# A fused decoder block on eight cores: gate buffer stored in halves, first attention head gated and loaded in two parts, modulation in two halves

**Trace summary.** The page is one execution under the profiler, slowest core; times in us unless marked ns, Lnnn a source line. Parts: engine busy times, 40 slices in busy tenths (PEclk is TensorE's granted clock), DMA queues, the critical chain, the costliest instruction groups (busy, mean ns, idle before and its releaser), DMA issues.

```text
span 1851.6 us, 38049 instructions; the slowest of 8 cores (1834.9 to 1851.6 us)
## 1 busy us (share of the span) xinstructions
PE 1655.4 (89%) x13888; PEld 1178.2 (64%) x13982; DVE 960.8 (52%) x1770; ACT 1024.4 (55%) x1157; POOL 602.5 (33%) x545
## 2 busy tenths in 40 slices
PE   0689889889886799999999999988879999999999
PEld 0445545545554588778777887754447888886444
DVE  3565545545553444544454444234667888886111
ACT  0345445445443498989999899842345555553000
POOL 0344334334333203518448000023223444442000
PEclk9999889999898799999999999999999999999999
DMA  9983444443534503215134022634573544452342
GB/s 248 181 180 105 120 115 121 124 104 106 135 103 94 155 2 115 63 43 143 47 98 120 2 54 56 129 104 116 155 150 41 63 59 52 55 66 61 111 114 91
DMA packets 163757, 185.21 MB, mean 100 GB/s; under 512 B 64180, under 2 KB 126132, under 8 KB 160824
## 3 DMA queue, kind: packets, MB, share of 16 engines
q1 hardware_dynamic: 104088, 152.75, 29.4%
q0 software_dynamic: 59488, 30.02, 13.3%
HBM read 168.59 MB, written 44.14 MB: 115 GB/s over the span
## 4 chain that ended last, share of the span: by engine, by line
PE 61%; DVE 14%; POOL 7%; issue 7%; DMA 6%; ACT 4%; SPq 1%; DVEq 0%; POOLq 0%; ACTq 0%
PE psum L1610 16%; PE psum L944 13%; PE psum L980 12%; PE psum L1645 8%; POOL arena L726 6%; DVE arena L647 6%; DMA SGS<-arena 3%; PE psum L1345 2%; DVE arena L655 2%; ACT arena L1053 2%; DMA arena<-ada_w 2%; DVE arena L633 2%; PE psum L1386 2%; PE psum L431 2%; PE psum L1388 1%
## 5 line engine op out<-in xcount | busy, mean ns | idle before, releaser
L1053 ACT ACTIVATE arena<-psum 128x1536 bf16<-128x1536 f32 (+1 forms) x392 | 528.2, 1434 | 52.2 <-PE psum L944 20.4
L944 PE MATMUL psum<-arena 96*128 96x256 bf16 (+1 forms) x2304 | 313.7, 272 | 11.8 <-ACT arena L1053 9.4
L1610 PE MATMUL psum<-arena 128*128 128x258 bf16 x2816 | 313.9, 274 | 8.3 <-ACT arena L1407 5.2
L980 PE MATMUL psum<-arena 128*128 128x256 bf16 (+1 forms) x2304 | 314.9, 272 | 4.0 <-issue 2.7
L441 PE MATMUL psum<-arena 128*128 128x512 bf16 x1250 | 297.3, 386 | 18.8 <-DVE arena L647 8.6
L1610 PEld LDWEIGHTS psum<-arena 128*128 128x128 bf16 x2816 | 275.9, 98 | 45.6 <-issue 8.6
L944 PEld LDWEIGHTS psum<-arena 96*128 96x128 bf16 x2304 | 203.3, 97 | 85.5 <-issue 52.3
L980 PEld LDWEIGHTS psum<-arena 128*128 128x128 bf16 x2304 | 221.1, 98 | 34.3 <-issue 6.3
L441 PEld LDWEIGHTS psum<-arena 128*128 128x128 bf16 x1312 | 126.2, 99 | 165.4 <-issue 37.4
L1656 ACT ACTIVATE arena<-psum,arena 128x512 f32<-128x512 f32 x176 | 136.3, 776 | 142.3 <-PE psum L1610 142.2
L1103 DVE RECIPROCAL arena<-psum 64x256 f32<-64x256 f32 (+1 forms) x72 | 114.4, 1588 | 86.3 <-PE psum L980 85.5
(11 more groups left out here) (138 smaller groups left out, 1676.0 us busy)
## 6 DMA issues: line engine op xcount, KB each, us to landing
arena<-xw SPq DMA_DIRECT2D x64, 512.0 KB, 4.3
arena<-ada_w SPq DMA_DIRECT2D x32, 512.0 KB, 3.9
arena<-wup POOLq DMA_DIRECT2D x44, 256.0 KB, 5.2
arena<-ada_w SPq DMA_DIRECT2D x8, 1024.0 KB, 24.3
arena<-w_in POOLq DMA_DIRECT2D x8, 1024.0 KB, 44.5
VS<-arena SPq DMA_DIRECT2D x16, 512.0 KB, 5.5
KS<-arena SPq DMA_DIRECT2D x16, 512.0 KB, 5.3
SGS<-arena SPq DMA_DIRECT2D x8, 1024.0 KB, 9.8
```

What stands on the lines that cost most here:

```text
L944: mm = e.matmul(bank(3 * sp + i, nq, off=o), lhsT=Kaug[hb_][0:96, kt * 128:(kt + 1) * 128], rhs=Qaug[hb_][0:96, s * 256 + q0:s * 256 + q0 ...
L980: mm = e.matmul(bank(out_bank(slot), nq, off=q0), lhsT=Vaug[hb_][:, 2 * n + ktl, :], rhs=pf[:, 512 * i + o:512 * i + o + nq], start=first ...
L1053: e.activation(out=pf[:, lo:n], in_=psum[:, sp * 1536 + lo:sp * 1536 + n], func=AF.Exp).then_inc(ex_s, 1)
L1610: mm = e.matmul(bank(step_pair[j] * 2 + i, 258), lhsT=W[:, k, which * 128:(which + 1) * 128], rhs=h2T[:, k, 2 * st_ + i, :], start=k == 0, ...
```

**Timings so far.**

| what | us |
|---|---|
| time, median of 3 runs | 1849.73 (1849.47 to 1971.01) |
| time of the profiled execution | 1853.12 |
| its span, slowest core (6) | 1851.6 |
| spans of the eight cores | 1834.9 to 1851.6 |
| mean granted TensorE clock, core 6 | 0.969 |

**Computes.**

```python
mod = c_act @ ada_w[l] + ada_b[l]
shift1, scale1, gate1, shift2, scale2, gate2 = [m[:, None, :] for m in jnp.split(mod, 6, axis=-1)]
h = rms_norm(x, norm1_g[l]) * (1 + scale1) + shift1
z = h @ w_in[l]
q, k, v, p, g_attn, g_pool = jnp.split(z, split_at, axis=-1)
q = rms_norm(heads(q), q_norm_g[l])
k = rms_norm(heads(k), k_norm_g[l])
attn = moba_attention(q, k, heads(v), rel_bias)
...
merged = (jax.nn.sigmoid(g_attn) * (attn @ w_branch_attn[l])
          + jax.nn.sigmoid(g_pool) * (pool @ w_branch_pool[l]))
x = x + gate1 * (merged @ w_out[l])
...
# in moba_attention:
k_mean = jnp.mean(k_blocks.astype(jnp.float32), axis=3).astype(k.dtype)
gate = jnp.einsum('bhsd,bhnd->bhsn', q, k_mean).astype(jnp.float32)
gate = jnp.where(past[None, None], gate, -jnp.inf)
_, sel = lax.top_k(gate, k_sel)          # k_sel = 3; own block is always attended
```

**Change tried.**

- `sgst` is stored in two halves of 8 columns, each with its own semaphore; each half is overwritten once its own store is done.
- `ada_w` is loaded and multiplied in two halves of columns, the sums of the first half go to TensorE ahead of the first transpose, and the loads of `Wkv` start later.
- k is transposed by a matmul with an identity that has a column of ones beside it, into float32 in two banks; ScalarE copies the ones' column (`ksum`) and the transposed keys apart.
- Own tiles 62 and 63 come before tiles 58 to 61. The first head's q, its keys and values of tiles 0 to 55 and the means of blocks 0 to 27 are loaded in the last steps, its query tiles 0 to 13 are gated before the last gates and 14 to 16 under them, and the rest of the keys and values is loaded after.
- Two small tables are loaded earlier, and the bias table is corrected head by head instead of for all heads ahead of attention.
- In steps without gates VectorE makes h and scales the next x ahead of multiplying the norm in; in the others the order stays.

```diff
+        idones = G([130], BF16)
+        ident_bf = idones[:, 0:128]
...
+        ksum = GM([64, 4], F32)
...
-        order = list(range(16)) + [64, 65] + list(range(16, 64))
+        order = list(range(16)) + [64, 65] + list(range(16, 58)) + [62, 63] + list(range(58, 62))
         NPOS = len(order)
         own = lambda wt: wt < 64 and wt % 8 >= 6
-        RING = (1, 2, 5, 3)
+        kv_first = [min((wt for wt in range(4 * g, 4 * g + 4)), key=order.index) for g in range(16)]
+        kv_last = [max((wt for wt in range(4 * g, 4 * g + 4)), key=order.index) for g in range(16)]
+        RING = (1, 2, 6, 3)
...
+        gates_after = lambda pos: gate_step[pos] if pos < NPOS else gate_tail[0:2] if pos == NPOS else gate_tail[2:]
...
+        def sync_gates(e, sl, half):
+            e.wait_ge(sg_s, sg_no[sl, 8 * half + 6] + 1)
+            e.dma_start(out=SGS_v[:, 8 * half:8 * half + 8, sl * 256:(sl + 1) * 256], in_=sgst[:, 8 * half:8 * half + 8]).then_inc(sgs_out[half], 16)
+
         def sync_proj(e):
             e.dma_start(out=cT, in_=cT_d).then_inc(cT_in, 16)
-            for kt in range(8):
...
+            for i in range(16):
+                half, kt = i // 8, i % 8
+                e.dma_start(out=adaw[kt][:, half * 1024:(half + 1) * 1024], in_=adaw_v[kt, :, half * 1024:(half + 1) * 1024]).then_inc((adaw2_in if half else adaw_in)[kt], 16)
...
+                if i in (8, 14, 15):
+                    sync_x(e, (8, 14, 15).index(i))
...
+                if pos == NPOS - 4:
+                    for i, (dst, src) in enumerate(((validb, validb_d), (notown, notown_d))):
+                        e.dma_start(out=dst, in_=src).then_inc(tab_in[i], 16)
...
-                        elif gt == 14:
-                            e.wait_ge(sg_s, sg_no[sl, 14] + 1)
-                            e.dma_start(out=SGS_v[:, :, sl * 256:(sl + 1) * 256], in_=sgst).then_inc(sgs_out, 16)
...
+                        elif gt % 8 == 6:
+                            sync_gates(e, sl, gt // 8)
+                if pos == NPOS - 1:
+                    sync_first_head(e)
+                if pos == NPOS:
+                    e.wait_ge(mm_s, last_grp[NPOS - 1] + 1)
+                    for i, (dst, src) in enumerate(((Tnear[:, 0], traw_d[:, 0]), (cmask, cmask_d), (rb31, rb31_d))):
+                        e.dma_start(out=dst, in_=src).then_inc(tab_in[2], 16)
+
+        def sync_first_head(e):
+            for i in range(2):
+                e.wait_ge(qst_out[i], 64)
+            e.wait_ge(qsth_out, 16)
+            e.dma_start(out=Qaug0[0:64, 0:QT], in_=QS[0]).then_inc(qa_in[0], 16)
+            sync_kmean(e, 0)
+            for i in range(2):
+                e.wait_ge(kst_out[i], 112)
+            e.dma_start(out=Kaug0[0:64, 0:56 * 128], in_=KS[0, :, 0:56 * 128]).then_inc(ka_in[0], 16)
+            for i in range(2):
+                e.wait_ge(vst_out[i], 112)
+            e.wait_ge(hb_s, NPOS)
+            e.dma_start(out=Vld[:, 0:56 * 64], in_=VS[0, :, 0:56 * 64]).then_inc(vld_in, 16)
...
+        def sync_kmean(e, i):
+            b0, b1 = ((0, 28), (28, 32))[i]
+            kmT4 = kmeanT[0:64].rearrange("p (hp two) b -> p hp two b", two=2)
+            e.wait_ge(kmp_s, i + 1)
+            if i:
+                e.wait_ge(gate1_s, 1)
+            e.dma_start(out=kmT4[:, :, 0, b0:b1], in_=kmp[i][0:64]).then_inc(kmt_in, 16)
+            e.dma_start(out=kmT4[:, :, 1, b0:b1], in_=kmp[i][64:128]).then_inc(kmt_in, 16)
...
             if kind == "k":
-                wt = order[pos]
                 for hp in range(4):
-                    e.matmul(psum[:, 6 * 512 + hp * 64 + wt: 6 * 512 + hp * 64 + wt + 1], lhsT=src[:, hp * 128:(hp + 1) * 128], rhs=onesb[:, 0:1],
-                             start=True, stop=True)
-            for hp in range(4):
-                tr = e.transpose(bank16(4)[:, hp * 128:(hp + 1) * 128], src[:, hp * 128:(hp + 1) * 128], ident_bf)
+                    tr = e.matmul(bank(4 + hp // 2, 129, off=hp % 2 * 129), lhsT=src[:, hp * 128:(hp + 1) * 128], rhs=idones[:, 0:129],
+                                  start=True, stop=True)
+            else:
+                for hp in range(4):
+                    tr = e.transpose(bank16(4)[:, hp * 128:(hp + 1) * 128], src[:, hp * 128:(hp + 1) * 128], ident_bf)
...
+            tensor_mod(e, 0)
             tensor_tr_h(e, 0)
-            tensor_mod(e)
+            tensor_mod(e, 1)
...
-                if pos < NPOS:
-                    for sl, gt in gate_step[pos]:
-                        if sl == 0 and gt % 4 == 0:
-                            e.wait_ge(Wg_in[gt // 4], 16)
-                        tensor_gates(e, sl, gt)
+                if pos == NPOS:
+                    tensor_gate1_first(e, 0)
+                for sl, gt in gates_after(pos):
+                    if sl == 0 and gt % 4 == 0:
+                        e.wait_ge(Wg_in[gt // 4], 16)
+                    tensor_gates(e, sl, gt)
+                    if (sl, gt) == (7, 10):
+                        tensor_gate1_first(e, 1)
                 if 1 <= pos <= NPOS and has_q(pos - 1):
                     tensor_tr_kq(e, "q", pos - 1)
...
+            kv = psum[:, 4 * 512:6 * 512].rearrange("p (b x) -> p b x", b=2)[:, :, 0:258].rearrange("p b (two t) -> p b two t", t=129)
+            e.copy(ksum[:, wt, :].rearrange("p (b two) -> p b two", two=2), kv[:, :, :, 128])
+            e.activation(out=Kst[gk_][:, :, tlk * 128:(tlk + 1) * 128].rearrange("p (b two) t -> p b two t", two=2), in_=kv[:, :, :, 0:128],
                          func=AF.Copy, scale=gkcol).then_inc(ct_s, 1)
 
...
-            if gt == 0 and sl >= 1:
-                e.wait_ge(sgs_out, 16 * sl)
+            if gt % 8 == 0 and sl >= 1:
+                e.wait_ge(sgs_out[gt // 8], 16 * sl)
             e.activation(out=sgst[:, gt:gt + 2, :], in_=bank(zb).rearrange("p (u t) -> p u t", t=256), func=AF.Sigmoid).then_inc(sg_s, 1)
...
+        def scalar_kmean(e, i):
+            e.wait_ge(km1_s, i + 1)
+            e.activation(out=kmp[i], in_=kms[i], func=AF.Copy, scale=gk256).then_inc(kmp_s, 1)
...
+                ac, aw = aacc0[:, half * 1024:(half + 1) * 1024], adaw[kt][:, half * 1024:(half + 1) * 1024]
...
+                    e.scalar_tensor_tensor(out=ac, in0=aw, scalar=cact[:, kt:kt + 1], in1=ac, op0=ALU.mult, op1=ALU.add).then_inc(mod0_s, 1)
+                if i == 14:
+                    vector_xscale(e, 0)
...
+                if pos == order.index(55) + 6:
+                    vector_kmean(e, 0)
+                gates = any(gate_step[p] for p in (pos - 1, pos) if 0 <= p < NPOS)
+                if not gates and pos + 1 < NPOS:
+                    vector_hT(e, pos + 1)
+                    vector_xscale(e, pos + 3)
                 if pos >= 1:
                     if has_q(pos - 1):
                         vector_nmul(e, "q", pos - 1)
                     else:
                         vector_nmul(e, "k", pos - 1)
-                if pos + 1 < NPOS:
+                if gates and pos + 1 < NPOS:
                     vector_hT(e, pos + 1)
-                if pos + 3 < NPOS:
+                if gates and pos + 3 < NPOS:
...
+        def vector_kmean(e, i):
+            b0, b1 = ((0, 28), (28, 32))[i]
+            ksv = ksum[:, 2 * b0:2 * b1, :].rearrange("p (b two) h -> p h b two", two=2)
+            e.wait_ge(ct_s, ct_no["k", order.index(55 if i == 0 else 61)] + 1)
+            e.tensor_tensor(out=kms[i], in0=ksv[:, :, :, 0], in1=ksv[:, :, :, 1], op=ALU.add).then_inc(km1_s, 1)
...
         def gpsimd_mod(e):
-            for i in range(2):
-                e.dma_start(out=Wkv[:, :, i * 512:(i + 1) * 512], in_=win_v[:, :, 512 + i * 512:1024 + i * 512]).then_inc(Wkv_in[i], 16)
-            e.wait_ge(const_s, 5)
+            e.wait_ge(const_s, 6)
             e.affine_select(out=identf, in_=identf, pattern=[[-1, 128]], compare_op=ALU.is_equal, fill=0.0, base=0,
                             channel_multiplier=1).then_inc(idsel_s, 1)
-            for pos in range(4):
+            e.wait_ge(mod0_s, 9)
+            e.dma_start(out=Wkv[:, :, 0:512], in_=win_v[:, :, 512:1024]).then_inc(Wkv_in[0], 16)
+            gpsimd_xrs(e, 0)
+            e.wait_ge(mod0_s, 14)
+            e.dma_start(out=Wkv[:, :, 512:1024], in_=win_v[:, :, 1024:1536]).then_inc(Wkv_in[1], 16)
+            for pos in range(1, 4):
                 gpsimd_xrs(e, pos)
-            e.wait_ge(mod0_s, 8)
+            e.wait_ge(mod0_s, 16)
+            e.wait_ge(ident_s, 1)
+            e.memset(Qaug0[0:64, QT:QP], 0.0).then_inc(qz_s, 1)
+            e.wait_ge(qz_s, 1)
+            e.memset(Qaug0[64:96, :], 0.0).then_inc(qz_s, 1)
+            e.wait_ge(qz_s, 2)
+            e.memset(Mf, 0.0).then_inc(qz_s, 1)
+            e.wait_ge(qz_s, 3)
...
         def sync_attention(e):
-            e.wait_ge(kmp_s, 1)
-            kmT4 = kmeanT[0:64].rearrange("p (hp two) b -> p hp two b", two=2)
-            e.dma_start(out=kmT4[:, :, 0, :], in_=kmp[0:64]).then_inc(kmt_in, 16)
```

(144 more changed lines are left out.)

141 lines of the change are left out of this document (54 added, 87 removed).

**Effect.** The edit saved 4.1% of the run time.

The changed kernel takes 1774.46 us (median of 4 runs, lowest 1772.79), the kernel before 1849.6 us in the same comparison: the ratio is 0.9591, with a 95% interval of 0.9573 to 0.9609, or 75 us less. One of its four runs, and some runs of every kernel here, had a lower granted clock on the cores of one die and took several per cent longer (1952.54 us this one); ratios, intervals and profiles leave such runs out. The profiled execution took 1772.79 us; its slowest core is now core 3.

A forecast was written before the change was run, and what follows sets the result against it. TensorE was taken to bound the projection stage, interrupted by stalls, and transfers the start. Terms: 34.7 + 10 + 19 + 2 + 3 - 2 + 6 + 3 = 76 us, so 1774 us, range 1755 to 1802.

The forecast's parts named there:

- the gate stage: Projection stage with gates: 34.7 us of stalls go, 10 us of slow matmuls after them, 6 us from key sums.
- the start: Until 120 us: bound by transfers, no bytes go away, so the halved modulation gives only some 3 us.
- The main cause: Projection stage: storing the gate buffer in halves removes TensorE's 34.7 us of waits behind the q copy on ScalarE.
- slow matmuls after the stalls: Projection stage: the clock is low after each of five stalls, estimated 2 us each, 10 us in all.
- The key sums: Key transposes: summing inside the transpose saves 0.08 us or a little more on each of 64 tiles, 6 us.
- The norm order: VectorE's order in projection steps without gates: touches few steps, gives nothing.
- The hand-over: Projections to attention: about 19 us of idle go with gating matmuls ahead and the first head's inputs loaded earlier.
- the end of the gates: End of gates to first scores: shortens by 2 us, as the table correction and half of VectorE's chain move away.
- faster first scores: Start of attention: slow first scores, 1.35 us for six, speed up for some 3 us.
- new waits: Hand-over to attention: 2 us taken back for waits that the change adds.
- The opposite case: Extra ScalarE copy and SyncE queue delay k and q copies: about 1825 us, or 1855 if store stalls move.

**Why the prediction was right in its sum, and where its terms were wrong.**

The prediction was 1774 us (range 1755 to 1802), measured were 1774.46 us. That the two agree so closely is luck: the gate stage was forecast some 10 us too high, the start 15 us too low, and a loss of 6.6 us in attention was not foreseen.

**The main cause, right.** More than half of the 75 us comes from the gate buffer. ScalarE waited for the store of the whole buffer before it could write the next slice's first gates; behind it in its queue stood the copy of q, and TensorE waited for that copy 31.0 us on the mean of the cores (28.1 to 34.0 us between 125 and 580 us). With the store in halves alone the kernel before fell by 39 us (1852.75 to 1813.61 us), the stage with gates by 39.4 us of the 41.2 us that it lost in the changed kernel, and the wait vanished from the list. The prediction put 34.7 us of idle time, read on the slowest core, and an estimated 10 us for slow matmuls after the stalls. By that run it is 30.2 us less idle time of TensorE and 9.2 us less busy time, with the clock granted at 0.50 for about 4 us of the stage where it had been about 40 us: a 10 us slice that had a granted clock of 0.56 before has 1.00 after. That mechanism was right, and its size 5 us too high. On the gate of the clock, the Trainium skill, TensorE: Matmul & The Clock Gate, section Part 1: The HAM clock gate, says that the array's full rate has to be earned by activity; these slices agree, 0.56 after a stall and 1.00 without one.

**The key sums, mis-sized.** The prediction gave the ones' column inside the key transposes 6 us over 64 tiles, from 0.08 us or a little more for the four small matmuls of a tile. The work did go, at that price: beside the halves, TensorE's busy time in the gate stage fell by 4.4 us, 0.08 us for each of its 54 key tiles. But the stage is only 1.8 us shorter than with the halves alone (409.8 against 411.6 us), since TensorE waits longer for VectorE's multiplication with the norm (14.7 us in the changed kernel, 11.4 us with the halves alone). The step left out is that TensorE's work counts in full only where nothing else ends the step. The key sums were not tried alone, and the ring of PSUM banks and the order of tiles changed with them, so which of these lengthened the waits is open.

**The start, the step that failed.** The prediction held that the start is bound by its bytes until 120 us, since the transfer engines are near full and no bytes go away, so that nothing but 3 us could be won. It was 18.1 us, 13.1 us before the first projection and 5.0 us between that and the first gates. By the runs with one edit each, the later loads of Wkv are worth 7.8 us of it and the new order of VectorE's work 10.5 us (next paragraph). Full transfer engines don't say whose bytes they carry. The 2 MB of Wkv were fetched beside the `ada_w` that the modulation waited for. With these two loads issued later and nothing else changed, VectorE's waits for `ada_w` fell from 27.4 to 15.2 us on core 6, and the first projection started at 52.3 instead of 64.3 us; the 1 us that is left for the halves of the modulation is not clear of the spread between kernels with the same start (64.3 to 65.7 us). The Trainium skill, DMA: Bandwidth & Descriptors, section Queues, rings and completion order, says that each transfer engine serves the queues that have work for it in turn, packet by packet. The run fits that, since loads from another queue that came later gave their 12 us to the one that was waited for; the turns themselves no run here shows. The earlier start was not kept whole: 7.8 of the 12.0 us reached the first gates, because TensorE then waited 4.2 us (core 3) for the second half of Wkv. The changed kernel still waits for these weights there, 4.9 us on the mean of the cores.

**The norm order, the second step that failed.** The prediction said that it touches few steps and gives nothing. Few is right, nothing is not. In the steps without gates TensorE waited about 2 us a step for h, since VectorE first stood waiting for the norm of k (its longest wait, for GpSimd: 187.9 us over the whole kernel on core 6) and made h only after it. With the order changed, the step goes from 6.2 us or more to about 4.1 us; in the kernel before the order alone shortened the stretch to the first gates from 59.7 to 49.2 us, and the changed kernel with the old order put back has 65.1 instead of 54.7 us there and is 13 us slower in all. The kernel before shows the waits in the timeline of TensorE, at 80 to 94 us:

```profile
80.68 3.61 PE L441 MATMUL psum<-arena 128*128 128x512 bf16 x16 [1.89 <-DVE arena L647]
...
87.02 3.40 PE L441 MATMUL psum<-arena 128*128 128x512 bf16 x15 [1.96 <-DVE arena L647]
```

The prediction looked at waits summed over 540 us, where these are 8.6 us in five waits, and dismissed them by the number of steps. In a stretch where TensorE is the limit, every such wait counted in full. The time gained was even a little more than the waits: with the order alone 8.5 us of idle time and 1.9 us of busy time went, at a mean granted clock of 1.00 instead of 0.98.

**The hand-over, right in its sum.** Between the last projection and the first scores, and just after, the prediction expected 22 us in all (19 us of idle, 2 us at the end of the gates, 3 us for faster first scores, less 2 us for new waits), measured are 22.6 us ahead of the first scores: 19.4 us less idle time of TensorE (24.4 to 5.0 us) and 3.1 us less busy time (22.9 to 19.8 us). With the two small tables loaded earlier and nothing else changed, the stretch fell by 7.8 us, from 47.3 to 39.5 us: the table was a wait of its own behind the one for q. From the start of the last gate matmul to the first scores it is 2.7 us less. The first scores did become faster, here on core 3, first before and then after:

```profile
620.42 2.61 PE L944 MATMUL psum<-arena 96*128 96x256 bf16 x12 [0.69 <-DVE arena L1095]
```

```profile
543.80 1.42 PE L1028 MATMUL psum<-arena 96*128 96x256 bf16 x12 [1.39 <-DVE arena L1193]
```

But the 3 us didn't come of it: a few us later the clock is low again (six score matmuls take 1.44 us at 547.85 us on core 3, as before the change, and the slice from 550 to 560 us has a granted clock of 0.78), after TensorE had stood idle 2.64 us for the first exp. From the first scores to the first halo group it is 31.5 us instead of 31.6 us. The new waits are there as expected: 3.2 us for the means of the last blocks on the mean of the cores, 3.87 us on core 3. The rest, the wait of 8 to 10 us for the load of q, was not tried alone.

**Attention, not foreseen.** It takes 6.6 us more. The prediction took the head by head correction of the bias table as a gain at the hand-over and didn't ask where the operations for the other seven heads would land. They stand on VectorE right ahead of the bias that ScalarE's exp waits for, 0.62 us each as a rule. Six of the seven periods from head to head are 0.5 to 0.8 us longer, and the second is 2.6 us longer (73.7 instead of 71.1 us, means of the cores), 6.4 us together. With the correction ten groups earlier attention took 580.3 us, nearly as in the kernel before (579.7 us), and the second period 71.5 us, so the place of the correction is the cause. The whole time of that kernel could not be told from that of the changed one.

**The opposite case** of the prediction, that the added copy on ScalarE and the longer SyncE queue hold up each step, did not come about: the only wait of TensorE for ScalarE in the stage is one of 1.2 us (core 3). Nor did the waits for the store move to the second half: ScalarE has one of them left, 1.0 to 4.8 us by core, where it had five.

**What to carry to other kernels.**

When an engine waits for a store before it can reuse a buffer, look at what stands behind it in its queue; cutting the buffer so that each part's store has several steps to land took away 39 us here. When transfers are saturated, ask whose bytes are waited for: the same bytes in another order gave 12 us at the start, of which 7.8 us were kept. Work taken from TensorE pays only where nothing else ends the step: 4.4 us less of it shortened a stage by 1.8 us. Price a reordering by the wait that it removes in each step, and place work that is moved off one critical path away from the next one: 0.6 us ahead of a bias, seven times, cost 0.5 to 0.8 us a head and 2.6 us in one head, nearly all of a loss of 6.6 us.

**What the runs showed of the hardware.**

VectorE's correction of the bias table takes 0.60 to 0.62 us when it is not disturbed. In the second head of the changed kernel it took 1.01 to 1.08 us on four cores and 2.34 us on core 6. There GpSimd's tensor_tensor on 128x1024 numbers ran just then (timelines of the changed kernel, core 6, first VectorE, then GpSimd):

```profile
648.33 2.34 DVE L1200 SCALAR_TENSOR_TENSOR arena<-arena 128x388 f32<-128x388 f32 x1
...
650.70 0.57 DVE L1238 TENSOR_TENSOR psum<-psum,arena 128x384 f32<-128x384 f32 x1
```

```profile
647.90 2.35 POOL L954 TENSOR_TENSOR arena<-arena 128x1024 f32<-128x1024 f32 x1
```

GpSimd ended at 650.25 us and VectorE 0.42 us later, the bias behind it was late, and ScalarE waited 3.92 us; that head's period on core 6 is 77.7 us, where the kernel before has 71.1 us. The Trainium skill, SBUF — State Buffer, section Who interferes with whom, says that a VectorE operation with two inputs in SBUF contends with a GpSimd operation that reads SBUF, and that the one that comes second is held until the other is done. By that rule, this correction has two such inputs and was held; the trace agrees. In the three kernels that correct head by head (the changed one, the one with the old norm order, the one with the correction ten groups earlier) the correction began 31 times on the eight cores while that tensor_tensor ran. It took 0.92 to 2.34 us, and each time it ended 0.42 us after GpSimd did.

Next to GpSimd's tensor_scalar, which has one input and a recorded span of 2.84 us, it was held only near that operation's start. Core 2 of the changed kernel, again first VectorE:

```profile
646.90 1.08 DVE L1200 SCALAR_TENSOR_TENSOR arena<-arena 128x388 f32<-128x388 f32 x1
```

```profile
646.45 2.84 POOL L952 TENSOR_SCALAR arena<-arena 128x1024 f32<-128x1024 f32 x1 [0.17 <-POOL arena L954]
```

Fifteen corrections in the same three kernels began during such a tensor_scalar. The eight that began up to 0.61 us after GpSimd's start took 0.92 to 1.40 us, and each ended 1.53 us after that start; the seven that began 1.27 us or more after it took 0.62 us. So with this operation the hold ended some 0.9 us after GpSimd's start (an estimate, 1.53 less 0.62 us), not at its end; there the measurement decides against the rule's "until the other is done".

No run took GpSimd's work away, so how much of the longer second head is due to this stays open. It is not all of it: on cores 0 and 5 the correction took 0.62 us and that head is still 73.5 and 73.7 us; on core 6 the same head also had a granted clock of 0.83 between 640 and 660 us.
